# Front loads queued in the order of their use, and one weight load moved from the recurrence into attention

**Profile.** How to read it: one execution, slowest core, us unless ns; L and a number is a source line. 1 busy time by engine, 2 the same in 40 slices (tenths; PEclk the granted TensorE clock), 3 DMA queues, 4 the chain that set the end, 5 groups by cost and what they waited for, 6 DMA issues and landing times.

```text
span 1300.5 us, 22827 instructions; the slowest of 8 cores (1292.0 to 1300.5 us)
## 1 busy us (share of the span) xinstructions
PE 1049.7 (81%) x7568; PEld 548.5 (42%) x7568; DVE 654.7 (50%) x1079; ACT 710.2 (55%) x1108; POOL 502.1 (39%) x549
## 2 busy tenths in 40 slices
PE   1478998899999999598767657474778888799998
PEld 0134444555555665243324324242434444344443
DVE  0437887233443344345446657556456666344355
ACT  0157886889989999266555746564234444311100
POOL 2135655201110000033465555655167777422332
PEclk9779999899999999699967778876589999999999
DMA  9941110843440000200220200006682221640058
GB/s 177 157 111 61 54 66 1 104 69 56 83 81 3 2 2 2 33 1 1 25 25 2 25 1 2 1 1 122 114 205 106 97 98 68 120 64 1 1 185 284
DMA packets 58484, 84.79 MB, mean 65 GB/s; under 512 B 17409, under 2 KB 43649, under 8 KB 58241
## 3 DMA queue, kind: packets, MB, share of 16 engines
q0 software_dynamic: 40848, 33.75, 18.4%
q1 hardware_dynamic: 17522, 49.59, 12.1%
HBM read 100.30 MB, written 16.79 MB: 90 GB/s over the span
## 4 chain that ended last, share of the span: by engine, by line
PE 56%; DVE 12%; issue 9%; ACT 9%; DMA 8%; POOL 4%; DVEq 1%; ACTq 0%; POOLq 0%; SPq 0%
PE psum L555 12%; PE psum L544 7%; PE psum L778 6%; PE psum L826 4%; PE psum L840 4%; PE psum L761 4%; PE psum L811 4%; DMA arena<-ada_w 3%; PE psum L635 2%; DVE arena L1302 2%; DMA arena<-x 2%; PE psum L626 2%; PE psum L515 2%; DVE arena L1347 2%; PE psum L617 2%
## 5 line engine op out<-in xcount | busy, mean ns | idle before, releaser
L957 ACT ACTIVATE arena<-psum 128x1024 bf16<-128x1024 f32 x288 | 270.9, 1050 | 21.9 <-PE psum L544 21.4
L555 PE MATMUL psum<-arena 128*128 128x129 bf16 x2304 | 186.1, 222 | 9.6 <-DVE arena L1224 7.0
L555 PEld LDWEIGHTS psum<-arena 128*128 128x128 bf16 x2304 | 132.1, 98 | 80.1 <-issue 79.9
L515 PE MATMUL psum<-arena 128*128 128x512 bf16 x544 | 124.4, 388 | 0.0
L544 PE MATMUL psum<-arena 64*128 64x512 bf16 x576 | 113.6, 387 | 2.2 <-ACTq L467 1.3
L778 PE MATMUL psum<-arena 128*128 128x512 bf16 x384 | 89.3, 391 | 17.0 <-ACT arena L1079 17.0
L1532 POOL TENSOR_TENSOR arena<-arena 128x4 f32<-128x4 f32 x16 | 20.4, 1272 | 209.9 <-DVE arena L1250 209.9
L608 PE MATMUL psum<-arena 128*128 128x512 bf16 (+1 forms) x320 | 86.2, 422 | 6.0 <-DMA arena<-even_w_in 4.5
L1690 POOL TENSOR_TENSOR arena<-arena 128x512 bf16<-128x512 f32 (+1 forms) x40 | 42.9, 1071 | 123.1 <-ACT arena L1024 123.1
L515 PEld LDWEIGHTS psum<-arena 128*128 128x128 bf16 x544 | 53.5, 100 | 63.0 <-issue 5.4
L1224 DVE COPY arena<-psum 128x390 f32<-128x390 f32 (+1 forms) x48 | 21.9, 512 | 98.7 <-PE psum L555 98.7
(11 more groups left out here) (199 smaller groups left out, 2021.5 us busy)
## 6 DMA issues: line engine op xcount, KB each, us to landing
arena<-x SPq DMA_DIRECT2D x48, 512.0 KB, 3.9
arena<-ada_w POOLq DMA_DIRECT2D x12, 1024.0 KB, 11.3
x<-arena SPq DMA_DIRECT2D x16, 512.0 KB, 3.4
out<-arena SPq DMA_DIRECT2D x16, 512.0 KB, 4.9
arena<-odd_w_in POOLq DMA_DIRECT2D x7, 1024.0 KB, 23.5
arena<-even_w_in POOLq DMA_DIRECT2D x6, 1024.0 KB, 51.3
arena<-even_w_in POOLq DMA_DIRECT2D x12, 256.0 KB, 6.0
arena<-ada_b SPq DMA_DIRECT2D x8, 256.0 KB, 5.4
```

The source lines that it names most:

```text
L515: ins = pe.matmul(bank(b), lhsT=hT[:, k, t * 128:(t + 1) * 128], rhs=wA[:, k, g * 512:(g + 1) * 512], start=(k == 0), stop=(k == 7))
L555: ins = pe.matmul(acc(m, t)[:, 0:129], lhsT=Et[n % 3][:, m, t * 128:(t + 1) * 128], rhs=vaug[:, j, h, 0:129], start=(j == 0 and s % 3 == 0 ...
L957: act.activation(out=Et[n % 3], in_=psum[:, b:b + 2, :], func=AF.Exp).then_inc(sem["expd"], 1)
```

**Timings so far.**

| what | value |
|---|---|
| time, median of 3 runs | 1304.23 us (1302.58 to 1306.05) |
| profiled execution | 1301.6 us, span of its slowest core 1300.5 us |
| busy: PE, ACT, DVE, POOL | 81%, 55%, 50%, 39% of the span |
| chain of waits, share of DMA | 8% (`ada_w` alone 3%) |
| 0 to 110 us: loads by the queue of GpSimd | 8.39 MB, 55.7% of the DMA engines' time |
| 0 to 110 us: loads by the queue of SyncE | 6.56 MB, 21.4% of the DMA engines' time |
| granted TensorE clock, 40 to 60, 60 to 80, 80 to 100 us | 0.79, 0.53, 1.00 |
| granted TensorE clock, 535 to 545, 545 to 555, 555 to 575 us | 0.50, 0.76, 1.00 |

**Reference program.**

```python
def even_layer(...):
    shift, scale, gate = adaln(c, ada_w, ada_b)          # silu(c) @ ada_w + ada_b
    shift_c, scale_c, gate_c = adaln(c_ctx, ada_w, ada_b)
    pl = split_cols(modulate(x, norm_g, shift, scale) @ w_in, EVEN_SPLITS)
    pc = split_cols(modulate(ctx, norm_g, shift_c, scale_c) @ w_in, EVEN_SPLITS)
    lam = exp(sum(lp[0] * lp[1])) - exp(sum(lp[2] * lp[3])) + lam_init
    k_c, v_c = attn_heads(pc[1], qk_gain[1]), pc[2]
    q_l = attn_heads(pl[0], qk_gain[0], rope) * A_HEAD_DIM ** -0.5
    k_l, v_l = attn_heads(pl[1], qk_gain[1], rope), pl[2]
    # softmax attention of q_l over context and latent keys: p0 - lam * p1
    o_al = diff_softmax_mix(q_l, concat(k_c, k_l), concat(v_c, v_l), lam)
    # gated linear recurrence in both directions; v is pl[5], pc[5]
    o_bl = hgrn2_bidir(pl[4], pl[5], pl[6], pl[7], lb, S_f, S_b)
    y = concat(attn_out(o_al) * silu(pl[3]), hgrn_out(o_bl) * silu(pl[8]))
    return x + gate * (y @ w_out)
```

**Modification.** In the front, SyncE loads the qk gains (`gC`) early and counts them on `cv`. It then holds back the modulation bias and the norm gain until the second `ada_w` block has landed, the first token tiles until the third has, and the remaining constants until the fourth has. ScalarE squares its first token tiles without waiting for the lambda vector, whose computation now stands behind the front on ScalarE and VectorE. The weights of the recurrence's v take the place of `wR` and are loaded when attention's block 8 has used `wR` for the last time, and the buffers behind it move.

```diff
     Et = [AR.bf16(2, 512) for _ in range(3)]
-    accS = AR.f32(8, 130)
     ep_f = AR.f32(4, 128)
     ep_o = AR.f32(4, 128)
     ep_y = [AR.bf16(4, 128), AR.bf16(4, 128)]
+    off_wR = AR.top
+    wR = AR.bf16(8, 512)
+
+    wV = wR
+    accS = AR.f32(8, 130)
     ep_s = [AR.f32(4, 8), AR.f32(4, 8)]
-    wR = AR.bf16(8, 512)
...
-    wV = AR.view(AR.ap[:, off_kg1:off_kg1 + 2048].bitcast(BF16), (8, 512))
...
# sync_program
         sp.dma_start(out=cvT, in_=cvec_d).then_inc(sem["cv"], 16)
+        sp.dma_start(out=gC, in_=qkg_d...).then_inc(sem["cv"], 16)
+
+        q.wait_ge(sem["ada_w"][1], 16)
         sp.dma_start(out=adab, ...).then_inc(sem["ada_b"], 16)
         sp.dma_start(out=gain_bc, ...).then_inc(sem["ada_b"], 16)
         for t in range(18):
             q.wait_ge(sem["x_sq"], t - 1)
             q.wait_ge(sem["m2"], t - 1)
+            if t == 0:
+                q.wait_ge(sem["ada_w"][2], 16)
             sp.dma_start(out=xt[t % 2], in_=src).then_inc(sem["n_x"][t % 2], 16)
             if t == 1:
-                sp.dma_start(out=gC, in_=qkg_d...).then_inc(sem["fconst"], 16)
+                q.wait_ge(sem["ada_w"][3], 16)
                 sp.dma_start(out=lamb, ...)   # then cosT, sinT, sublnT
# scalar_program
-        q.wait_ge(sem["cv"], 16)
+        q.wait_ge(sem["cv"], 32)
         act.activation(out=csT, in_=cvT, func=AF.Silu).then_inc(sem["cs"], 1)
-        q.wait_ge(sem["fd"], 4)
+        scalar_front(act, q)
+        q.wait_ge(sem["fd"], 8)
         act.activation(out=lamt[:, 2:4], in_=lamt[:, 0:2], func=AF.Exp).then_inc(sem["lam_exp"], 1)
-        scalar_front(act, q)
# vector_program
+        q.wait_ge(sem["cv"], 32)      # gC scaled, gS made from it: five small operations
...
         q.wait_ge(sem["ada_b"], 32)
         for n in range(4):            # shift and scale
...
-        q.wait_ge(sem["fconst"], 80)  # gC scaled, lambda sums, subln, gS, wait for lam_exp, lamt
-        vector_front(dve, q)
+        vector_front(dve, q)
+        q.wait_ge(sem["fconst"], 64)  # lambda sums, subln, wait for lam_exp, lamt
# vector_hgrn, queries
+            if h == 1:
+                q.wait_ge(sem["v_pj"], 18)
# gpsimd_program, attention
+            if B == 8:
+                q.wait_ge(sem["r_mm"], 8)
+                pool.dma_start(out=wV, in_=ewin_r[:, :, 2560:3072]).then_inc(sem["wGV"][1], 16)
# gpsimd_front
-                q.wait_ge(sem["fd"], 9)
+                q.wait_ge(sem["fd"], 5)
+                q.wait_ge(sem["fconst"], 64)
# gpsimd_hgrn
-        pool.dma_start(out=wV, in_=ewin_r[:, :, 2560:3072]).then_inc(sem["wGV"][1], 16)
...
-            if h == 1:                # keys
-                q.wait_ge(sem["v_pj"], 18)
```

More of the change, by code:

```diff
@@ L215, in build @@
     qg = [[AR.bf16(16, 192) for _ in range(2)] for _ in range(2)]
-    off_kg1 = AR.top + 2 * 1728
     off_kg0 = AR.top
     kg = [[AR.bf16(18, 192) for _ in range(2)] for _ in range(2)]
-    wV = AR.view(AR.ap[:, off_kg1:off_kg1 + 2048].bitcast(BF16), (8, 512))
+    assert P_TOP + 2 * SEQ + 2 * 1536 <= off_wR and off_wR + 2048 <= P_TOP + 2 * SEQ + 4 * 1536
     vtok = AR.bf16(18, 512)
@@ L390, in sync_program @@
         sp.dma_start(out=cvT, in_=cvec_d).then_inc(sem["cv"], 16)
+        sp.dma_start(out=gC, in_=qkg_d.rearrange("w (a c) -> w a c", c=32).partition_broadcast(128)).then_inc(sem["cv"], 16)
+        q.wait_ge(sem["ada_w"][1], 16)
         sp.dma_start(out=adab, in_=adab_d[0, 0:2048].rearrange("(n c) -> n c", c=512).partition_broadcast(128)).then_inc(sem["ada_b"], 16)
@@ L396, in sync_program @@
             q.wait_ge(sem["m2"], t - 1)
+            if t == 0:
+                q.wait_ge(sem["ada_w"][2], 16)
             sp.dma_start(out=xt[t % 2], in_=src).then_inc(sem["n_x"][t % 2], 16)
             if t == 1:
-                sp.dma_start(out=gC, in_=qkg_d.rearrange("w (a c) -> w a c", c=32).partition_broadcast(128)).then_inc(sem["fconst"], 16)
+                q.wait_ge(sem["ada_w"][3], 16)
                 sp.dma_start(out=lamb, in_=lam_d.partition_broadcast(128)).then_inc(sem["fconst"], 16)
@@ L1124, in vector_program @@
             dve.tensor_copy(out=(cs0, cs1)[r], in_=csT[:, :, r].unsqueeze(2).to_broadcast([128, 8, 128])).then_inc(sem["cs"], 1)
+        q.wait_ge(sem["cv"], 32)
+        dve.tensor_scalar(out=gC[:, 0, :, :], in0=gC[:, 0, :, :], scalar1=0.125, scalar2=None, op0=ALU.mult).then_inc(sem["fd"], 1)
+        q.wait_ge(sem["fd"], 1)
+        for w in range(2):
+            dve.tensor_scalar(out=gS[:, w, 0, :], in0=gC[:, w, 1, :], scalar1=-1.0, scalar2=None, op0=ALU.mult).then_inc(sem["fd"], 1)
+            dve.tensor_copy(out=gS[:, w, 1, :], in_=gC[:, w, 0, :]).then_inc(sem["fd"], 1)
         q.wait_ge(sem["ada_b"], 32)
@@ L1135, in vector_program @@
                     dve.scalar_tensor_tensor(out=dst, in0=dst, scalar=1.0, in1=gain_bc[:, cols], op0=ALU.add, op1=ALU.mult).then_inc(sem["mods"], 1)
-        q.wait_ge(sem["fconst"], 80)
-        dve.tensor_scalar(out=gC[:, 0, :, :], in0=gC[:, 0, :, :], scalar1=0.125, scalar2=None, op0=ALU.mult).then_inc(sem["fd"], 1)
+        vector_front(dve, q)
+        q.wait_ge(sem["fconst"], 64)
         dve.tensor_tensor(out=lamb[:, 0:64], in0=lamb[:, 0:64], in1=lamb[:, 64:128], op=ALU.mult)
         dve.tensor_tensor(out=lamb[:, 128:192], in0=lamb[:, 128:192], in1=lamb[:, 192:256], op=ALU.mult).then_inc(sem["fd"], 1)
-        q.wait_ge(sem["fd"], 2)
+        q.wait_ge(sem["fd"], 6)
         dve.tensor_reduce(out=lamt[:, 0:1], in_=lamb[:, 0:64], op=ALU.add, axis=AX.X).then_inc(sem["fd"], 1)
@@ L1143, in vector_program @@
         dve.tensor_scalar(out=sublnT, in0=sublnT, scalar1=1.0 - LAM_INIT, scalar2=None, op0=ALU.mult).then_inc(sem["fd"], 1)
-        for w in range(2):
-            dve.tensor_scalar(out=gS[:, w, 0, :], in0=gC[:, w, 1, :], scalar1=-1.0, scalar2=None, op0=ALU.mult).then_inc(sem["fd"], 1)
-            dve.tensor_copy(out=gS[:, w, 1, :], in_=gC[:, w, 0, :]).then_inc(sem["fd"], 1)
         q.wait_ge(sem["lam_exp"], 1)
         dve.scalar_tensor_tensor(out=lamt[:, 4:5], in0=lamt[:, 3:4], scalar=-LAM_INIT, in1=lamt[:, 2:3], op0=ALU.add, op1=ALU.subtract).then_inc(sem["fd"], 1)
-        vector_front(dve, q)
         stage_end(dve, q, 1)
```

**After the run.** Change in run time: -0.79%.

The kernel after takes 1296.4 us (median of 5 runs, 1290.58 to 1373.74) against 1304.23 us before; the ratio of the undisturbed runs is 0.9921, with a 95% interval of 0.9892 to 0.9949, so 7 to 14 us are gained. The run of 1373.74 us had one die at a lower clock and, like such runs further down, is left out of the ratio. The median of the other four is 1294.1 us. The profiled execution took 1297.23 us.

What follows compares the result with a forecast made beforehand. The prediction took both the front and the recurrence's start to be bound by loads. With 7 to 8 us from the front and 6 to 7 us from the recurrence, about 14 us come off, giving 1290 us (range 1284 to 1297).

Steps and rivals of the forecast that it cites:

- The recurrence is worth 6 to 7 us: Recurrence's start: TensorE's idle wait for the v weights, about 6 us, goes and first v matmuls partly run faster; 6 to 7 us.
- The fourth modulation block lands 4 to 6 us earlier: Front: with fewer loads ahead of it, the fourth `ada_w` block lands 4 to 6 us earlier, near 42 us.
- TensorE's last modulation matmuls run colder and lose up to 1.5 us: Front: the last modulation matmuls, 5.3 us at a mixed clock, may run wholly at the low one, losing up to 1.5 us.
- 4 us of constants, lambda, table load and squares leave the chain: Front, between modulation's end and the first tile's modulation: this work is done before or deferred, taking 4 us off the chain.
- The front's start carries through, because the tiles run as a chain: Front's token tiles: chained behind the first, they pass on its earlier start, 5 + 4 - 2 = 7 to 8 us.
- The strongest way to the other side: Front: held-back loads starve first tiles, attention's weights stop tile 2; 8 us lost, only the recurrence gains, about 1306 us.

**Why the prediction was right or wrong.**

The prediction was 1290 us (1284 to 1297), with 7 to 8 us from the front and 6 to 7 us from the recurrence. The direction was right, and the measured median of 1296.4 us lies at the upper edge of the range; by the ratio, 0.9921, the gain was about 10 us instead of 14. The main cause of the outcome is that TensorE no longer waits for the v weights at the start of the recurrence. With that load alone moved, the kernel took 0.9923 (0.9885 to 0.9961) of the time before, against 0.9921 for the whole change, and the stretch from the recurrence's first projection to its fifth fell from 50.7 to 42.9 us (median core). The front brought less than forecast: changed alone it gave 2 to 7 us by the times and 0.6 us by the traces, instead of 7 to 8. That the total still came out in the range is in part luck, as the prediction added a front gain that the traces do not show to a recurrence gain that by itself measured as much as the whole.

- *The recurrence is worth 6 to 7 us.* Right in mechanism, near in size. Of the 7.8 us gained in the first stretch, 5.2 are idle time of TensorE that is gone (7.1 before, 1.9 with the load moved alone); for the rest the clock is the likely cause. TensorE spent 13.2 us of that stretch at its lower level (1.2 GHz) in the kernel before and 5.6 us with the load moved; the first 16 v matmuls went from 6.0 to 4.6 us on the median core (from 6.50 to 3.45 us on the slowest ones). Over the whole recurrence, the executions with the late load took 400.4 to 403.6 us (median core) and those with the early one 396.2 to 396.5 us, so 4 to 7 us remained.
- *The fourth modulation block lands 4 to 6 us earlier.* Mis-sized. Over 24 cores each, TensorE started on the four blocks 12.7, 12.3, 7.0 and 2.8 us earlier. The bias and gain loads (1.5 MB), now issued behind the second block, and the first two token tiles (1 MB) behind the third, each took part of the lead back before the fourth block. Only 0.64 MB of constants really moved behind it.
- *TensorE's last modulation matmuls run colder and lose up to 1.5 us.* Right in kind, and just over the bound: the fourth block's matmuls took 1.6 us longer, so of the 2.8 us, 1.2 us were left at their end.
- *4 us of constants, lambda, table load and squares leave the chain.* Right. From the end of the last modulation operation to the first tile's modulation it was 4.3 us before and 0.1 us after, on every core. All told, the first tile was modulated 5.4 us earlier on the median core, and projected 3.8 us earlier.
- *The front's start carries through, because the tiles run as a chain.* This step failed. The prediction saw that one token load of 7.8 us shares the DMA engines with attention's weights, and took that as unchanged. But the last of these weights land at 75.3 us before and 76.7 us after (median core). Up to then the DMA engines are busy nearly without a break (mean share 1.0 over the first 76 us before and the first 77 us after, slowest cores), so their end follows from the bytes in the queues, which the change does not lessen. The lead put one more token load, that of the fifth tile, into the crowded time. From its issue to its use 4.7 us had passed, now 8.0 us, and the lead fell from 3.8 us, where the third tile was modulated, to 1.0 us at the fifth. ScalarE works in order, so the same wait held back its copy of an earlier tile, and on the slowest core TensorE stood still for 3.65 us. That the contention did it is shown by leaving out half of these weight loads under both fronts, one execution each: then the seventh tile still had a lead of 3.2 us, while with all of them no pairing of three executions each gave more than 1.1 us there. At the start of attention 2.5 us of the 2.8 us at the first projection were left; with all the weights 3.8 us became 0.6 us. The Trainium skill, "DMA: Bandwidth & Descriptors", section "Queues, rings and completion order", states that each DMA engine goes round between the queues that have work, packet by packet; the trace fits that, in that a token load that takes 3.3 us with the queues empty took 8.4 us beside the weights.
- *The strongest way to the other side* was the held-back loads starving the first tiles, with weights stopping tile 2. Its mechanism was half right: not the weights themselves, but the token load that shares the engines with them, held tile 2. It took back the lead and did not turn it into a loss.

What stays open: the front alone measured 0.9966 (0.9947 to 0.9985), 2 to 7 us. The traces account for 0.6 us on the median core and for about 3 us on the slowest one, which the metric sees. The rest is not placed. With the front alone the recurrence was 3.2 us shorter than in the kernel before in the first pair of executions and 0.9 us in the second, while two executions of the kernel before differed by 1.7 us, so swing and gain can't be told apart. For the same reason it is not settled whether the front adds anything to the whole change, whose ratio (0.9921) is that of the recurrence's part alone (0.9923).

**What to carry to other kernels.**

Where the start of a kernel is bound by bytes, as here, reordering loads may help only up to the moment when the last of them lands. Find that moment, list which loads the lead pushes ahead of it, and price those at their crowded duration. A load that one stage waits for alone, and that fits into an idle stretch of the stage before, is the safer gain: it is worth the wait and the low clock behind it.

**What the runs showed of the hardware.**

VectorE and GpSimd held each other up. In the kernel before, VectorE's second modulation started 0.2 us behind GpSimd's first addition and took 2.86 us; in the kernel after, where it came first, it took 1.28 us and the addition 2.91 instead of 2.00 us. VectorE in the kernel before:

```profile
58.74 1.28 DVE L1165 SCALAR_TENSOR_TENSOR arena<-arena 128x1024 f32<-128x1024 f32 x1 [1.64 <-ACT arena L897]
60.40 2.86 DVE L1165 SCALAR_TENSOR_TENSOR arena<-arena 128x1024 f32<-128x1024 f32 x1 [0.37 <-ACT arena L897]
```

VectorE in the kernel after:

```profile
51.06 2.48 DVE L1173 SCALAR_TENSOR_TENSOR arena<-arena 128x1024 f32<-128x1024 f32 x2
```

In the kernel after, the addition stands ahead of the load of tile 2, so 0.9 us of the lead went there. The Trainium skill, "SBUF — State Buffer", section "SBUF: two separate sides", has it that the two share a pair of ports, which the first to start holds for its whole instruction; for a VectorE operation with two inputs in SBUF, as this one, that holds against a GpSimd operation that reads SBUF. The durations agree: whichever began later was the one that was stretched.

The same recurrence code, behind the same late load, took between 400.4 and 403.6 us on the median core of four executions, and 403.6 and 401.9 us in two of the same kernel. From its thirteenth projection to its last it took 224.6 and 223.3 us in the kernel before and 222.4 and 222.5 us with the front alone, with 96.2, 88.7, 88.7 and 89.9 us of that at TensorE's lower clock level (medians of eight cores).
